# Loading each chunk of an expert's weights as two pieces of 4 KB per partition

**Trace summary.** The page is one execution under the profiler, slowest core; times in us unless marked ns, Lnnn a source line. Parts: engine busy times, 40 slices in busy tenths (PEclk is TensorE's granted clock), DMA queues, the critical chain, the costliest instruction groups (busy, mean ns, idle before and its releaser), DMA issues. The chain is left out here.

```text
span 1987.6 us, 23933 instructions
## 1 busy us (share of the span) xinstructions
PE 1914.0 (96%) x8826; PEld 1554.7 (78%) x8826; DVE 1363.3 (69%) x1447; ACT 898.2 (45%) x1000; POOL 506.5 (25%) x268
## 2 busy tenths in 40 slices
PE   7999999999999999999999999999999999999992
PEld 6877888888888878778887777877887887888882
DVE  6438757756677669543055664667999898989995
ACT  3225334322323451231003124146878887877883
POOL 3520014000000005526562645500222221222222
PEclk9999999999999999999999999999999999999996
DMA  5311203656652333342326261235999999999994
GB/s 177 113 64 43 57 22 119 199 173 203 203 169 100 96 93 92 100 171 93 106 85 233 85 254 64 89 138 196 365 358 378 359 369 375 374 379 366 375 361 158
DMA packets 115306, 385.37 MB, mean 194 GB/s; under 512 B 21845, under 2 KB 24196, under 8 KB 88734
## 3 DMA queue, kind: packets, MB, share of 16 engines
q1 hardware_dynamic: 98800, 349.88, 49.0%
q10 hardware_dynamic: 10382, 25.42, 4.0%
q0 software_dynamic: 6048, 9.03, 1.3%
HBM read 353.49 MB, written 43.79 MB: 200 GB/s over the span
## 5 line engine op out<-in xcount | busy, mean ns | idle before, releaser
L3098 DVE TENSOR_TENSOR m_lo<-m_raw,m_hi 128x2048 fp32r<-128x2048 f32 x200 | 449.1, 2284 | 12.5 <-ACT m_hi L3021 12.4
L3021 ACT ACTIVATE m_hi<-m_raw 128x2048 fp32r<-128x2048 f32 x200 | 382.9, 1921 | 104.5 <-DMA m_raw<-in_w_exp_gate_dram 69.3
L264 PE MATMUL ps<-xhi,whi 128*128 128x512 f32 x936 | 373.6, 399 | 5.6 <-DVE xlo L493 3.3
L266 PE MATMUL ps<-xhi,wlo 128*128 128x512 f32 x936 | 365.3, 390 | 0.0
L265 PE MATMUL ps<-xlo,whi 128*128 128x512 f32 x936 | 365.0, 390 | 0.0
L241 POOL TENSOR_SCALAR whi<-raw 128x2048 fp32r<-128x2048 f32 (+1 forms) x55 | 105.4, 1917 | 825.4 <-PE ps L266 725.6
L243 POOL TENSOR_TENSOR wlo<-raw,whi 128x2048 fp32r<-128x2048 f32 (+1 forms) x55 | 255.1, 4638 | 4.6
L264 PE MATMUL ps<-m_hi,xt_hi 128*128 128x512 f32 x544 | 217.0, 399 | 9.1 <-DVE xt_lo L3103 7.5
L265 PE MATMUL ps<-m_lo,xt_hi 128*128 128x512 f32 x544 | 213.9, 393 | 0.0
L266 PE MATMUL ps<-m_hi,xt_lo 128*128 128x512 f32 x544 | 212.9, 391 | 0.0
L264 PEld LDWEIGHTS ps<-xhi,whi 128*128 128x128 f32 x936 | 176.2, 188 | 47.0 <-issue 9.1
(11 more groups left out here) (493 smaller groups left out, 2992.7 us busy)
## 6 DMA issues: line engine op xcount, KB each, us to landing
m_raw<-in_w_exp_gate_dram SPq DMA_DIRECT2D x68, 1024.0 KB, 6.8
m_raw<-in_w_exp_up_dram SPq DMA_DIRECT2D x68, 1024.0 KB, 6.7
m_raw<-in_w_exp_down_dram SPq DMA_DIRECT2D x68, 1024.0 KB, 6.6
raw<-in_w_in_dram SPq DMA_DIRECT2D x42, 1024.0 KB, 5.2
ada_w<-in_w_ada_dram ACTq DMA_DIRECT2D x48, 512.0 KB, 4.3
y_rows<-xhi SPq DMA_DIRECT2D x39, 512.0 KB, 10.8
raw<-in_w_up_dram SPq DMA_DIRECT2D x16, 1024.0 KB, 5.4
raw<-in_w_down_dram SPq DMA_DIRECT2D x16, 1024.0 KB, 5.2
```

The costliest lines, as they stand in the source:

```text
L264: nc.tensor.matmul(o, lh, rh, start=start, stop=False)
L266: return nc.tensor.matmul(o, ll, rh, start=False, stop=stop)
L3021: nc.scalar.activation(m_hi[s][:], m_raw[s][:], ACT.Copy).then_inc(m_split, 1)
L3098: nc.vector.tensor_tensor(m_lo[s][:], m_raw[s][:], m_hi[s][:].bitcast(F32), ALU.subtract).then_inc(m_low, 1)
```

**Old kernel.**

| what | value |
|---|---|
| median of three runs | 1992.21 us (1983.45, 1992.21, 1993.82) |
| span of the profiled execution | 1987.6 us |
| TensorE (PE) busy | 1914.0 us, 96% of the span |
| VectorE busy | 1363.3 us, 69% |
| ScalarE busy | 898.2 us, 45% |
| GpSimd busy | 506.5 us, 25% |
| moved by DMA | 385.37 MB in 115306 packets |
| issues of expert weights | 68 for each of gate, up and down, 1024 KB each, 6.6 to 6.8 us from issue to landing |

**Task.**

```python
def expert_block(args):
    xb, e = args
    return jnp.dot(jax.nn.silu(jnp.dot(xb, w1[e])) * jnp.dot(xb, w3[e]), w2[e])

y_pad = lax.map(expert_block, (h_pad, block_e)).reshape(P, D)
```

**Modification.** The chunk's 8 KB on a partition were one run in DRAM: four rows of 512 floats, or two rows of 1024. They become two runs of 4 KB: for gate and up two rows each from the upper and the lower half of the matrix, for down one row each from neighbouring blocks of 128 rows. The tokens' rows (`token_of`), the modulation columns (`mod_p`), the hidden rows and the order of the left factors (`place_of`) follow the new order. Sizes of tiles, chunks and matmuls stay.

```diff
--- before.py
+++ after.py
@@ -2139,7 +2139,7 @@
         def token_of(x, n):
 
             t, half = n % TT, n // TT
-            return by_row(x[:, t, half * T:half * T + T], 4)
+            return by_row(x[:, t, half * T:half * T + T])
 
         MS = 6
         m_raw = [place(f"m_raw{c}", o_raw + c * CHUNK, [P, CHUNK]) for c in range(MS)]
@@ -2152,23 +2152,28 @@
         xt_lo = place("xt_lo", o_arena + D, [P, KT, P], F32R)
         m_split, m_low, m_used, xt_h, xt_l = (sem(n) for n in ("m_split", "m_low", "m_used", "xt_h", "xt_l"))
 
-        def by_row(x, k):
-
-            return x.rearrange("p (k q) -> p k q", k=k)
-
-        def by_feature(x, k):
-
-            return x.rearrange("p (q k) -> p k q", k=k)
+        def by_row(x):
+
+            return x.rearrange("p (j r) -> p j r", j=2)
+
+        def by_feature(x):
+
+            return x.rearrange("p (r j) -> p j r", j=2)
+
+        def place_of(part, k):
+
+            return k // 2 * 4 + k % 2 * 2 + part
 
         def load_expert(sp, e, c, s):
 
             which, part = c // 2, c % 2
             name = ("w_exp_gate_2", "w_exp_up_2", "w_exp_down_2")[which]
-            rows, cols = (4, DE) if which < 2 else (2, D)
-            first = e if isinstance(e, int) else None
-            rows_of = slice(part * rows * P, (part + 1) * rows * P)
-            w = IN[name][0][first:first + 1, rows_of, :] if first is not None else IN[name][0][bass.ds(e, 1), rows_of, :]
-            sp.dma_start(m_raw[s][:], w.rearrange("e (p k) n -> p (e k n)", p=P)).then_inc(m_in[s], 16)
+            w = IN[name][0][e:e + 1] if isinstance(e, int) else IN[name][0][bass.ds(e, 1)]
+            if which < 2:
+                src = w.rearrange("e (h a p j) n -> a p (e h) (j n)", h=2, a=2, j=2)[part]
+            else:
+                src = w.rearrange("e (a k p) n -> a p (e k) n", a=2, k=2)[part]
+            sp.dma_start(m_raw[s][:].rearrange("p (h x) -> p h x", h=2), src).then_inc(m_in[s], 16)
 
         with phase() as block:
             @block.sync
@@ -2192,8 +2197,8 @@
                 sp.dma_start(mod_flat.rearrange("(j p) -> j p", p=P), mod_t[:]).then_inc(mt_out, 16)
                 sp.wait_ge(mt_out, 16)
                 for i in range(2):
-                    sp.dma_start(mod_p[:, i, :].rearrange("p (h k) -> p h k", h=2),
-                                 mod_flat[i * D:i * D + D].rearrange("(h q k) -> q h k", h=2, k=4)).then_inc(mp_in, 16)
+                    sp.dma_start(mod_p[:, i, :].rearrange("p (x j) -> p x j", j=2),
+                                 mod_flat[i * D:i * D + D].rearrange("(x q j) -> q x j", x=4, j=2)).then_inc(mp_in, 16)
                 sp.wait_ge(lin_full, 4 * (U_out[1] + 1))
                 sp.dma_start(c_moe[:, 0:EPG + NE], IN["k_moe"][:, 0:EPG + NE]).then_inc(rt_in, 16)
                 sp.dma_start(cols_row, IN["k_moe"][:, EPG + NE:]).then_inc(rt_in, 16)
@@ -2360,7 +2365,7 @@
                 def token_low(n):
 
                     dve.wait_ge(tok_hi, n + 1)
-                    v.scalar_tensor_tensor(token_of(hm_lo, n), by_feature(ps[:, TOKENS[n], :], 4), tok_scale[:, n % TT:n % TT + 1],
+                    v.scalar_tensor_tensor(token_of(hm_lo, n), by_feature(ps[:, TOKENS[n], :]), tok_scale[:, n % TT:n % TT + 1],
                                            token_of(hm_hi, n).bitcast(F32), ALU.mult, ALU.subtract).then_inc(tok_lo, 1)
 
                 def chosen(of, out):
@@ -2818,7 +2823,7 @@
                 for n in range(2 * TT):
                     if n >= 1:
                         row_copy(n)
-                    nc.scalar.activation(token_of(hm_hi, n), by_feature(ps[:, TOKENS[n], :], 4), ACT.Identity,
+                    nc.scalar.activation(token_of(hm_hi, n), by_feature(ps[:, TOKENS[n], :]), ACT.Identity,
                                          scale=tok_scale[:, n % TT:n % TT + 1]).then_inc(tok_hi, 1)
                     if n == 3:
                         act.wait_ge(rt, mark["less"])
@@ -2829,9 +2834,10 @@
                 act.wait_ge(xs_pad, 1)
                 for d in range(2 * KT):
                     half, f = d // KT, d % KT
+                    col = f // 4 * 4 + f % 2 * 2 + f // 2 % 2
                     act.wait_ge(xs_full, d + 1)
-                    nc.scalar.activation(xs[:, f, half * T:half * T + T], ps[:, SPREAD[d % 7], :], ACT.Identity, bias=mod_p[:, 0, f:f + 1],
-                                         scale=mod_p[:, 1, f:f + 1]).then_inc(xs_done, 1)
+                    nc.scalar.activation(xs[:, f, half * T:half * T + T], ps[:, SPREAD[d % 7], :], ACT.Identity, bias=mod_p[:, 0, col:col + 1],
+                                         scale=mod_p[:, 1, col:col + 1]).then_inc(xs_done, 1)
                     if d in (1, 3, 5, 7):
                         s = d // 2
                         act.wait_ge(m_in[s], 16)
@@ -2867,7 +2873,7 @@
 
         def hidden_rows(b):
 
-            return ps[:, b, :].rearrange("p (a q k) -> p a k q", a=2, k=2)
+            return ps[:, b, :].rearrange("p (a k q) -> p a k q", a=2, k=2)
 
         y_got = place("y_got", o_raw, [P, TT, K2, D])
         fin_t = place("fin_t", o_raw + K2 * TT * D, [P, TT, D])
@@ -2958,9 +2964,10 @@
                     s, rows = o % MS, CHUNK // (T * len(banks))
                     for k in range(rows):
                         kk = part * rows + k
+                        at = place_of(part, k) if rows == 4 else kk
                         for j, bk in enumerate(banks):
                             cols = slice((k * len(banks) + j) * T, (k * len(banks) + j) * T + T)
-                            last = three(ps[:, bk, :], lhs_hi[:, kk, :], lhs_lo[:, kk, :], m_hi[s][:, cols],
+                            last = three(ps[:, bk, :], lhs_hi[:, at, :], lhs_lo[:, at, :], m_hi[s][:, cols],
                                          m_lo[s][:, cols], kk == 0, kk == 2 * rows - 1)
                     last.then_inc(m_used, 1)
```

**Outcome.** Change in run time: +0.87%.

| kernel | median, us | runs (lowest to highest) | ratio to before, 95% interval |
|---|---|---|---|
| before | 1991.15 | 4 (1983.45 to 1993.82) | |
| after | 2006.15 | 4 (2003.35 to 2007.88) | 1.0087 [1.0067, 1.0107] |

The kernel became 15.0 us slower by the medians, 0.75%; the interval of the ratio, 1.0087, includes this. The profiled execution after took 2007.88 us, its span is 2006.1 us against 1987.6 us.

The account below looks back on a forecast made before the run. TensorE and the DMA engines were taken to bound the expert stage side by side. Fixed packet costs of up to some 14 us, counted at about a third, 5 us, on the time before gave 1997 us, range 1984 to 2014.

Parts of the forecast that it names:

- Two resources at their ends in the expert stage: In the expert stage TensorE is busy 98.4 and 99.1 of each 100 us, DMA engines a 0.98 share at 370 to 376 GB/s.
- No other part of the change matters: Copies of rows and modulation columns keep their sizes and lie before the expert stage or in its slack; no cost added.
- Each packet has a fixed cost: In the expert stage's weight queue, 17 ns a packet plus 40 ns per KB: two 4 KB packets take 4.8% more than one 8 KB.
- The line: Straight line through the expert stage's queue rows (380 GB/s) and the other packets' (339 GB/s): 17 ns fixed, 40 ns per KB.
- A third of the upper bound, 5 us: Packet cost in the expert stage was at most some 14 us; about a third was taken, other transfers having idle ends.
- The strongest way to the other side: Expert stage: shorter packets cost nothing, only TensorE's last idle time, under 1.6%, comes back, ending at 1984 us; faster had chance 0.18.
- the rival: Expert stage: shorter packets share engines better at no cost, TensorE's last idle time returns, 1984 us; faster had chance 0.18.
- The likeliest case, within 0.5%: The whole kernel's time stays within 0.5% of before; chance 0.47, against 0.18 for faster and 0.35 for slower.
- the sum: Whole kernel's forecast of 1997 us, with 5 us put in for fixed packet costs in the expert stage.

**Why the prediction was right in its direction and its range, and wrong in its cause.**

The main cause: the new loads read a chunk of gate or up from two places that lie 1 MB apart in DRAM, and at that distance the DMA engines move less while busy, 367 instead of 380 GB/s, so that the gate chunks land later. With the new loads alone the kernel took 2005.2 us, with all of the change but the loads 1987.2 us (before, beside them: 1988.9 us); with packets just as small from one run of 1 MB it took 1987.1 us, and from places 1.5 MB and 512 KB apart 1984.8 us (before, beside it: 1988.5 us). With packets of 8 KB, as before, but from two places 1 MB apart, it took 1998.4 us where the kernel before took 1985.0 us, most of the slowdown without one packet more.

- **Two resources at their ends in the expert stage.** Right. The DMA engines were as busy after as before (96.1% and 95.6% of 510 us in the weight queue), moved 3.4% less while busy, and the stage took 3.1% longer, 603 instead of 585 us.
- **No other part of the change matters.** Right: without the new loads the ratio to before was 1.000 [0.998, 1.002].
- **Each packet has a fixed cost, 17 ns by a straight line through the queue's rows, at most 4.8% for 4 KB against 8 KB.** This is the step that failed. In the expert stage itself, 8 KB packets ran at 380 GB/s while busy, 4 KB packets from one run of 1 MB at 377 and 2 KB packets at 360; worked out from these runs as the prediction did, that is some 3 ns a packet for 4 KB and 6 to 7 ns for 2 KB, an estimate. The size of 4 KB cost the kernel nothing that could be measured (0.999). The line took two stages of the kernel for two sizes of packet, but they differ in more than the size: elsewhere the DMA engines are partly idle (a share of 0.24 from 1200 to 1300 us), and packets of 2.2 KB on average ran at 339 GB/s. Both its sizes are means over mixed packets, too: the 185.21 MB of the expert stage would fill 22609 packets of 8 KB, and the queue counts 25424. That the line's 4.8% lies near the 3.4% found is chance.
- **A third of the upper bound, 5 us.** Wrong: the medians moved by 15.0 us. I discounted a cost that was not there and left out the one that was, the distance between the two places, which the diff shows: h selects the upper or lower half of a matrix of 2 MB.
- **The strongest way to the other side: shorter packets cost nothing, only TensorE's last idle time comes back, 1984 us.** Right on the packets: with 4 KB packets alone the kernel took 1987.1 and 1984.8 us in the two runs, 1.7 and 3.7 us less than before beside them, not the 8 us of the rival. The place of the rows outweighed it.
- **The time.** 2006.15 us lies in the range of 1984 to 2014 us, slower than before as forecast, but by luck: the cost that the sum put in wasn't there, and another of like size was. The likeliest case, within 0.5%, was not what came (ratio 1.0087 [1.0067, 1.0107]). More than 0.5% slower had a chance of 0.35.

On the way from the DMA to the end, the prediction reckoned with the busy time of the engines alone. In the trace ScalarE waits 17.0 us longer for gate chunks, the tokens' high part behind them comes late, and TensorE waits 11.3 us longer for the tokens, most of the 18 us by which the stage grew. In two places it then runs for some 3 us at a lower granted clock, some 1.7 us lost in each (an estimate). These falls were seen beside waits of 1.86 and 1.85 us; waits of 1.97 and 2.04 us in the same trace had none behind them, and that they belong to the waits is not shown.

Why 1 MB costs is not shown. The Trainium skill, DMA: Bandwidth & Descriptors, section "Latency and other measured facts", has rates that fall when partitions lie a large power of two apart in DRAM, with aliasing of memory channels as a guess; there, at a distance of 4 MB from each partition to the next, 4 KB more restored the full rate. The runs here agree that a distance can cost. They read another pattern, two places for a chunk and not one for each partition, and there a few KB were no remedy: at 1016 KB, 8 KB short of 1 MB, the whole cost was there (ratio to before 1.0085), at 960 KB about a third of it (1.0028), and where half the chunks came from two places 1.5 MB apart none (0.998).

**What to carry to other kernels.**

When a load is cut in pieces, look at where in DRAM the pieces lie before the size of the packets: here 4 KB packets cost no time and a distance of 1 MB did. A rate per packet size read off different stages of a kernel mixes in everything else in which they differ; one run that changes the size alone costs little and tells. And where DMA and TensorE end together, look for what the loads still have in hand: here 3.4% less rate made the stage 3.1% longer, while 2 KB packets, with 5% less rate but the engines busy 99.7% instead of 95.6% of the time, cost 11 us, under 2% of the stage.

**What the runs showed of the hardware that was not expected.**

- With 4 KB packets, the cost of two places is not one of exactly 1 MB: the ratio of the kernel's time to before was 1.0085 at 1016 KB, 1.0077 at 1 MB, 1.0028 at 960 KB, 1.0015 at 896 KB, and 0.998 where half the chunks had a distance of 1.5 MB and half one of 512 KB.
- A weight queue that reads from places 1 MB or 1016 KB apart is slower while busy (364 to 369 GB/s with 4 KB packets against 377 from one run, 374 with 8 KB packets against 380), with hardly a larger busy share (95.2% to 96.4% against 95.6% before); 2 KB packets were slower too (360 GB/s), but took the busy share to 99.7%, so that their loss of time was smaller than that rate alone suggests.
- A pause of TensorE of 1.86 us was followed by some 3 us at a granted clock towards the 1.2 GHz level, with matmuls 0.43 us apart instead of 0.23 us; pauses of 1.97 and 2.04 us in the same trace were not, and the clock also fell at 1372 us after pauses (0.86 and 1.17 us) behind which it had stayed at 1.00 before the change.
